# Summed tiles and shifted squares in the layer norms, one reciprocal for four head norms, and a new order in the inversion

**Profiler page.** The page is one execution under the profiler, slowest core; times in us unless marked ns, Lnnn a source line. Parts: engine busy times, 40 slices in busy tenths (PEclk is TensorE's granted clock), DMA queues, the critical chain, the costliest instruction groups (busy, mean ns, idle before and its releaser), DMA issues.

```text
span 2885.0 us, 37636 instructions
## 1 busy us (share of the span) xinstructions
PE 2714.5 (94%) x15676; PEld 2150.7 (75%) x15676; DVE 1524.9 (53%) x2185; ACT 1023.8 (35%) x1520; POOL 18.3 (1%) x38
## 2 busy tenths in 40 slices
PE   7999799989999999899999999999998788999997
PEld 4756476668888778677788887888875487788886
DVE  5975647565334653544642447424465766553344
ACT  3344335443223354124422234222345422432222
POOL 0100000000000000000000000000000000000000
PEclk9999999999999998899999999999999999899998
DMA  7721021113232221001223232233232100132322
GB/s 298 264 84 56 32 88 59 59 59 99 91 107 77 91 85 44 30 30 59 83 88 108 92 91 88 93 97 102 79 96 66 59 3 3 59 110 84 112 78 71
DMA packets 71304, 243.38 MB, mean 84 GB/s; under 512 B 7904, under 2 KB 8160, under 8 KB 70112
## 3 DMA queue, kind: packets, MB, share of 16 engines
q1 hardware_dynamic: 66240, 222.11, 24.1%
q0 software_dynamic: 4896, 18.88, 1.8%
HBM read 238.86 MB, written 2.10 MB: 84 GB/s over the span
## 4 chain that ended last, share of the span: by engine, by line
PE 87%; DVE 6%; ACT 3%; issue 2%; DMA 1%; SPq 0%; ACTq 0%; DVEq 0%
PE bank L398 86%; ACT work L1423 1%; DVE work L1996 1%; DMA work<-w_ada 1%; PE bank L582 1%; DVE work L2107 1%; ACT weights_high L1458 1%; DVE weights_low L2013 1%; DVE rstd L2003 0%; DVE residual L1996 0%; DVE work L2130 0%; ACT normed L1423 0%; ACT silu_gate L1423 0%; ACT L1423 0%; PE bank L1181 0%
## 5 line engine op out<-in xcount | busy, mean ns | idle before, releaser
L398 PE MATMUL bank<-normed,weights_high 128*128 128x512 f32 x4848 | 1546.2, 400 | 37.7 <-ACT normed L1423 37.7
L398 PEld LDWEIGHTS bank<-normed,weights_high 128*128 128x128 f32 x4848 | 917.1, 191 | 267.3 <-issue 81.1
L398 PE MATMUL bank<-normed,weights_low 128*128 128x512 f32 x2424 | 957.4, 395 | 0.0
L1458 ACT ACTIVATE weights_high<-ring 128x1024 fp32r<-128x1024 f32 (+2 forms) x431 | 420.7, 979 | 911.7 <-PE bank L398 911.4
L2013 DVE TENSOR_TENSOR weights_low<-ring,weights_high 128x1024 fp32r<-128x1024 f32 (+2 forms) x431 | 484.0, 1126 | 467.5 <-ACT weights_high L1458 464.3
L398 PEld LDWEIGHTS bank<-normed,weights_low 128*128 128x128 f32 x2424 | 463.2, 191 | 98.5
L398 PE MATMUL bank<-hidden,weights_high 128*128 128x512 f32 x1408 | 433.4, 389 | 0.0
L398 PEld LDWEIGHTS bank<-hidden,weights_high 128*128 128x128 f32 x1408 | 264.3, 188 | 54.9
L2262 DVE TENSOR_TENSOR silu_gate<-bank,rstd 128x512 f32<-128x512 f32 x176 | 120.8, 690 | 329.1 <-PE bank L398 329.1
L398 PE MATMUL bank<-hidden,weights_low 128*128 128x512 f32 x704 | 273.9, 389 | 0.0
L398 PE MATMUL bank<-work 64*64 64x64 f32 (+6 forms) x1600 | 146.1, 314 | 7.3 <-ACT work L1423 3.5
(11 more groups left out here) (231 smaller groups left out, 1858.8 us busy)
## 6 DMA issues: line engine op xcount, KB each, us to landing
ring<-w_k SPq DMA_DIRECT2D x303, 512.0 KB, 3.4
ring<-w_d SPq DMA_DIRECT2D x64, 384.0 KB, 3.0
ring<-w_d SPq DMA_DIRECT2D x64, 320.0 KB, 2.9
work<-w_ada POOLq DMA_DIRECT2D x32, 512.0 KB, 6.0
work<-w_shift SPq DMA_DIRECT2D x4, 1024.0 KB, 12.4
work<-w_ada SPq DMA_DIRECT2D x7, 512.0 KB, 19.0
constants<-cst_in SPq DMA_DIRECT2D x1, 2176.0 KB, 19.9
residual<-x_in SPq DMA_DIRECT2D x4, 512.0 KB, 6.1
```

What stands on the lines that cost most here:

```text
L398: return pe.matmul(o, lhsT, rhs, start=start, stop=stop, skip_group_check=True)
L1458: nc.scalar.activation(WH[:, u % SPLIT, 0:w], RING[:, u % SLOTS, 0:w], ACT.Copy).then_inc(unit_high, 1)
```

**Old kernel.**

| what | value |
| --- | --- |
| time, median of 3 (lowest, highest) | 2886.54 us (2885.61, 2889.53) |
| the profiled execution: its own time, its span | 2886.83 us, 2885.0 us |
| TensorE matmul busy | 2714.5 us (94%) |
| VectorE busy | 1524.9 us (53%) |
| ScalarE busy | 1023.8 us (35%) |
| mean granted TensorE clock | 0.966 |
| the chain that ended last | TensorE 87%, VectorE 6%, ScalarE 3%, issue 2%, DMA 1% |

**Reference program.**

```python
def _layer_norm(x, eps):
    mu = jnp.mean(xf, axis=-1, keepdims=True)
    xc = xf - mu
    var = jnp.mean(xc * xc, axis=-1, keepdims=True)
    return (xc * lax.rsqrt(var + eps)).astype(x.dtype)

def first_block(...):
    for l in range(DEPTH):                     # DEPTH 2, x is 512 tokens x 1024 features, fp32
        mod = c @ w_ada[l] + b_ada[l]
        shift, scale, gate = jnp.split(mod, 3, axis=-1)
        h = _layer_norm(x, LN_EPS) * (1.0 + scale[:, None, :]) + shift[:, None, :]
        proj = h @ w_in[l]                     # 2816 features
        q, k, v, g_a, cu, cb, cc, g_c, fu, g_f = jnp.split(proj, split_idx, axis=-1)
        q = _axial_rope(_rms_norm(q.reshape(b, s, N_Q_HEADS, HEAD_DIM), q_gain[l]), row_ang, col_ang)
        k = _axial_rope(_rms_norm(k.reshape(b, s, N_KV_HEADS, HEAD_DIM), k_gain[l]), row_ang, col_ang)
        y_attn = _attention(q, k, v) * jax.nn.silu(g_a)
        y_conv = cb * _short_conv(cc * cu, conv_w[l]) * jax.nn.silu(g_c)
        y_four = _fourier(fu, f_mix[l]) * jax.nn.silu(g_f)
        y = jnp.concatenate([y_attn, y_conv, y_four], axis=-1) @ w_out[l]
        x = _layer_norm(DEEPNORM_ALPHA * x + (1.0 + gate[:, None, :]) * y, LN_EPS) * ln_g[l] + ln_b[l]
    return x

# second_block, two rounds: SwiGLU, a mixer, SwiGLU, each between RMS norms. The mixer of the
# even round holds a gated delta rule in chunks of 64 tokens:
    sol = lax.linalg.triangular_solve(L + jnp.eye(C, dtype=L.dtype), rhs,
                                      left_side=True, lower=True, unit_diagonal=True)
```

**Modification.**

- Start: the weights of the shift part of the modulation are loaded behind three weight units instead of ahead of two; VectorE sums the eight input tiles, and one fp32 matmul makes the mean; all matmuls of the shift rows come behind those of the mean square.
- Norm behind the output projection ("pln"): VectorE adds up the tiles as they are evicted, half of the features give a provisional shift (one fp32 matmul in the middle of a unit), squares are taken of the shifted tiles under the projection, and behind it one matmul gives the mean and one the last squares; the variance is the mean square less the squared offset.
- Norm ahead of the input projection of layer 1: squares are taken about the mean of the bias vector, tile by tile, on ScalarE, which now also adds the bias; VectorE adds them up.
- Head norms: four of the five write their sums to 32 rows each of one bank, so that one square root and one reciprocal serve four; four "pick" matmuls spread the result; the rotation takes a stream shuffle on VectorE in place of five fp32 matmuls.
- Modulation weights: four chunks a unit in units 0 to 7 instead of three a unit and the rest in units 13 to 15.
- Inversion: the multiplications by the decay and the turns of the values are placed behind the steps of a level.

```diff
 ROPED = (K0, Q0, Q0 + 1, Q0 + 2, Q0 + 3)
...
-            for i in range(4):
-                sp.dma_start(BIG[:, 32 + 4 * i:36 + 4 * i, :], w_shift[:, 4 * i:4 * i + 4, :]).then_inc(shift_in[i], 16)
-
...
-            for u in range(2):
+            for u in range(LEAD):
                 load(u, "k", u)
+            for i in range(4):
+                sp.dma_start(BIG[:, 32 + 4 * i:36 + 4 * i, :], w_shift[:, 4 * i:4 * i + 4, :]).then_inc(shift_in[i], 16)
             sp.dma_start(BIG[:, 22:24, :], c_in).then_inc(c_copies_in, 16)
             for u in range(KT):
                 sp.dma_start(scale_chunk(u), w_ada[0][:, 2 * u:2 * u + 2, :]).then_inc(scale_in[u], 16)
-            for u in range(2, SLOTS):
-                load(u, "k", u)
+            load(LEAD, "k", LEAD)
...
-                        spread(norm)
+                    if midway and k == 4:
+                        midway()
                     ins = product(o, wh[:, col(k)], wl[:, col(k)], hs(x), ls(x), x == 0, x == count - 1)
...
             def layer_norm(norm, after):
-                mean_over_features(norm, "mean", lambda k: X[:, k, :], PS[6], after)
                 if norm == ("ln", 0):
-                    for i in range(2):
-                        shift_rows(i)
-                mean_over_features(norm, "ms", lambda k: tile(k), PS[7], lambda k: act_done("sq", norm, k))
+                    pe.wait_ge(*dve_done("xsum"))
+                    step(mm(PS[6][:], cst("onesD"), tile(0)), "mean", norm)
+                    mean_over_features(norm, "ms", lambda k: tile(k), PS[7], lambda k: act_done("sq", norm, k))
+                elif norm[0] == "ln":
+                    mean_over_features(norm, "mean", lambda k: X[:, k, :], PS[6], after)
+                    pe.wait_ge(*dve_done("qsum", norm))
+                    step(mm(PS[7][:], cst("onesD"), tile(0)), "ms", norm)
+                else:
+                    pe.wait_ge(*dve_done("qsum", norm))
+                    mm(PS[7][:], cst("onesD"), tile(0), stop=False)
+                    pe.wait_ge(*act_done("sq", norm, 6))
+                    mm(PS[7][:], cst("onesD"), tile(6), start=False, stop=False)
+                    pe.wait_ge(*dve_done("rsum", norm))
+                    step(mm(PS[6][:], cst("onesD"), tile(17)), "mean", norm)
+                    pe.wait_ge(*act_done("sq", norm, KT - 1))
+                    step(mm(PS[7][:], cst("onesD"), tile(7), start=False), "ms", norm)
...
+                        elif j >= FILLING:
+                            pe.wait_ge(*dve_done("rn", l, 3))
...
                 def rms(i):
                     pe.wait_ge(*act_done("rsq", l, i))
-                    step(mm(PS[6][:], cst("blk64"), tile(17 + i)), "rms", l, i)
-
-                def rot(i):
-                    pe.wait_ge(*dve_done("rn", l, i))
-                    if i:
-                        pe.wait_ge(*dve_done("rotated", l, i - 1))
-                    step(mm(PS[7][:], cst("perm"), tile(ROPED[i])), "rot", l, i)
+                    if i < 4:
+                        ins = mm(PS[6][32 * i:32 * i + 32, :], cst("blk64")[:, 32:96:2], tile(17 + i))
+                    else:
+                        ins = mm(PS[7][:], cst("blk64"), tile(17 + i))
+                    step(ins, "rms", l, i)
+
+                def pick(i):
+                    if i < 2:
+                        pe.wait_ge(*dve_done("roots", l))
+                        pe.wait_ge(*act_done("rsd", l, 4))
+                    else:
+                        pe.wait_ge(*dve_done("rn", l, i - 2))
+                    step(mm(PS[6 + i % 2][:], cst("pick")[:, col(i)], tile(17)), "pick", l, i)
 
...
-                        rot(j - K0 - 3)
+                    if j in (V0, V0 + 1):
+                        pick(2 * (j - V0))
+                        pick(2 * (j - V0) + 1)
 
                 def fill(p, i):
...
+                def mean_of_four():
+                    pe.wait_ge(*dve_done("rsum4", ("pln", l)))
+                    step(mm(PS[6][:], cst("onesD"), tile(16)), "mean4", ("pln", l))
+
...
                     nx(1, level)
-                    if level <= 3:
-                        decay_query_key(level)
-                    elif level == 4:
-                        turn_delta_values(0)
-                    else:
-                        turn_delta_values(2)
                     if level % 2:
                         part(u, 4, 6)
                     else:
                         part(u, 0, 2)
+                    if level == 5:
+                        turn_delta_values(1)
                     xnx(0, level)
                     xnx(1, level)
-                    if level == 4:
-                        turn_delta_values(1)
-                    elif level == 5:
-                        turn_delta_values(3)
+                    if level <= 3:
+                        decay_query_key(level)
+                    else:
+                        turn_delta_values(2 * level - 8)
                     if level % 2:
                         part(u, 6, KT)
                         u += 1
                     else:
                         part(u, 2, 4)
+                turn_delta_values(3)
 
                 for c in range(NCH):
...
             pe.wait_ge(start_in, 16)
+            step(mm(PS[5][:, 0:KT], cst("onesD"), VEC[:, VCOL["lnb"]:VCOL["lnb"] + KT]), "lnb")
             for l in range(DEPTH):
...
+                act.wait_ge(*dve_done("var", norm))
+                a(RSTD[:, 0, :], tile(19), ACT.Sqrt, "sd", norm, bias=v("eps5"), chain=False)
+
+            def shifted_squares(k, l):
+                act.wait_ge(*dve_done("xs", ("pln", l), k))
+                a(tile(k), tile(8 + k), ACT.Square, "sq", ("pln", l), k, chain=False)
+
+            def residual_norm(l):
+
+                norm = ("pln", l)
+                shifted_squares(KT - 1, l)
+                act.wait_ge(*dve_done("off", norm))
+                a(tile(19), tile(19), ACT.Square, "off", norm, chain=False)
+                variance_root(norm)
+
+            def biased(l, k):
+
+                act.wait_ge(*dve_done("xn", ("pln", l), k))
+                a(X[:, k, :], X[:, k, :], ACT.Identity, "x", l, k, bias=v("lnb", 8 * l + k), chain=False)
+
+            def following_norm(l):
+
+                norm = ("ln", l)
+                for k in range(KT):
+                    biased(l - 1, k)
+                    if k:
+                        act.wait_ge(*act_done("x", l - 1, k - 1))
+                        a(tile(k - 1), X[:, k - 1, :], ACT.Square, "sq", norm, k - 1, bias=SHIFT[:, 0:1], chain=False)
+                act.wait_ge(*act_done("x", l - 1, KT - 1))
+                a(tile(KT - 1), X[:, KT - 1, :], ACT.Square, "sq", norm, KT - 1, bias=SHIFT[:, 0:1], chain=False)
+                act.wait_ge(*pe_done("mean", norm))
+                a(tile(18), PS[6][:], ACT.Square, "off", norm, bias=SHIFT[:, 0:1], chain=False)
+                variance_root(norm)
+
             def high(u):
...
+                        l = int(name[8])
+                        if j == 4:
+                            act.wait_ge(*pe_done("mean4", ("pln", l)))
+                            a(tile(18), PS[6][:], ACT.Copy, "mean4", ("pln", l), scale=2.0, chain=False)
+                            shifted_squares(0, l)
+                            shifted_squares(1, l)
+                        elif j == 5:
+                            for k in (2, 3, 4):
+                                shifted_squares(k, l)
+                        elif j == 6:
+                            shifted_squares(5, l)
+                            shifted_squares(6, l)
+                        elif j == 7:
+                            root_table()
...
                 for j in range(K0, FILLING):
+                    if j == V0 - 1:
+                        act.wait_ge(*pe_done("rms", l, 3))
+                        a(tile(17), PS[6][:], ACT.Sqrt, "rsd", l, 0, bias=v("eps6"), chain=False)
+                    elif j == V0:
+                        act.wait_ge(*pe_done("rms", l, 4))
+                        a(tile(21), PS[7][:], ACT.Sqrt, "rsd", l, 4, bias=v("eps6"), chain=False)
                     evict(j, ACT.Copy)
...
 
-            def layer_norm(norm, l, first):
+            def bias_mean():
+
+                dve.wait_ge(*pe_done("lnb"))
+                d(ve.reduce_sum(SHIFT[:, 1:2], PS[5][:, 0:KT], AX_X))
+                d(ve.tensor_scalar(SHIFT[:, 0:1], SHIFT[:, 1:2], -1.0 / KT, None, ALU.mult), "lnb", chain=False)
+
+            def normed_input(l, after):
+
+                for k in range(KT + 1):
+                    if k < KT:
+                        d(stt(tile(8 + k), tile(8 + k), MOD[:, l, 8 + k:9 + k], RSTD[:, 1, :], ALU.mult, ALU.mult),
+                          "t", f"first{l}", k, chain=False)
+                    if k:
+                        dve.wait_ge(*act_done("t", f"first{l}", k - 1))
+                        d(stt(H[:, KT + k - 1, :], tile(7 + k), MOD[:, l, k - 1:k], H[:, k - 1, :].bitcast(F32),
```

(242 more changed lines are left out.)

28 lines of the change are left out of this document (12 added, 16 removed).

**Outcome.** Change in run time: -0.41%.

| | before | after |
| --- | --- | --- |
| time, median of 6 | 2886.07 us | 2874.81 us |
| ratio, 95% interval | | 0.9959, [0.9949, 0.9969] |
| the profiled execution: its time, its span | 2886.83, 2885.0 us | 2870.33, 2868.5 us |
| TensorE matmul busy | 2714.5 us | 2682.8 us |
| VectorE busy | 1524.9 us | 1548.2 us |

A forecast was written before the change was run, and what follows sets the result against it. TensorE has work for 94% of the span, so only its standstills or norms alone can give time. Terms 8 + 8 + 6 + 10 - 4 + 5 = 33 us, held back to 31, gave 2856 us, range 2841 to 2871.

The forecast's parts named there:

- the norms and the start: First norm's start, norms between the layers and norm behind layer 1: savings of 8, 8 and 6 us.
- the head norms with the modulation chunks: Layer 0's input projection: 10 us from vanished VectorE waits, less 4 us for more DMA demand.
- the inversion: In the inversion, decay multiplications hold TensorE for 6.8 us and more; 5 us counted as saved.
- three reciprocals and the late chunks go, so these waits should vanish: 10 us: Layer 0's input projection: TensorE's waits of 6.0 and 3.9 us on VectorE should vanish, saving 10 us.
- less 4 us for DMA: Layer 0's input projection: four modulation chunks a unit ask more of saturated DMA, which may give 4 us back.
- The start: Projection's first product near 42 us instead of 48.6, at the full clock: 8 us saved.
- Between the layers: From the output projection's last product, 35 us against 45.6 before, less 3 us for a slower clock: 8 us saved.
- Behind layer 1: The norm behind layer 1 loses both sums of 7.15 us and regains some short steps: 6 us saved.

**Why the prediction was wrong.**

The forecast was 2856 us, a gain of 30; measured were 11.3. The direction was right. Added up in the forecast's own terms, the norms and the start should have given 22 us and gave 14.2; the head norms with the modulation chunks should have given 6 and cost 14.2; the inversion should have given 5 and gave 12.2. The second missed by 20 us and is the step that failed; that the other two misses, 8 us down and 7 us up, nearly cancel is luck.

**The main cause.** The change is a net gain because of the inversion: its stretch fell from 69.1 to 56.9 us, and with the new order alone in the old kernel 17.6 us less were measured in all (13.6 to 21.9). The new norms and the new start are worth about as much again: with them alone the first feed-forward layer started at 598.7 us instead of 612.9. The new head norms and the denser modulation chunks take those 14.2 us back, so that in the changed kernel this layer starts at 612.9 us again.

**The step that failed: "three reciprocals and the late chunks go, so these waits should vanish: 10 us", less 4 us for DMA.** It was a net gain of 6 us in the forecast and is a loss of 14.2. The waits did not vanish: in the changed kernel TensorE waits for the softmax for 6.6 us in layer 0 (6.0 before) and for 6.9 us in layer 1 (none before). I counted the work that VectorE loses, and not where the rest of it stands. Before, each head norm had its reciprocal and rotation under a unit of the projection. Afterwards the sums of four heads must be complete before anything starts, so one more reciprocal, and three of five rotations, move to the opening of the attention, where TensorE soon stands still without the first softmax. Each rotation also has four VectorE instructions instead of three (2.8 us instead of 2.1), since the shuffle comes on top. VectorE's timeline of the changed kernel at the opening of the attention in layer 1 (start us, us, what; idle before and its releaser):

```profile
445.61 1.23 DVE L2090 TENSOR_TENSOR weights_low<-ring,weights_high 128x1024 fp32r<-128x1024 f32 x1 [1.72 <-ACT weights_high L1516]
446.75 3.35 DVE L2288 RECIPROCAL work<-work 128x512 f32<-128x512 f32 x1
450.13 0.75 DVE L2073 SCALAR_TENSOR_TENSOR work<-work,vectors 128x512 f32<-128x512 f32 x1
450.92 0.69 DVE L2321 TENSOR_REDUCE softmax_stats<-bank 128x1 f32<-128x512 f32 x1
...
452.51 0.72 DVE L2294 STREAM_SHUFFLE work<-work 128x512 f32<-128x512 f32 x1
453.27 0.69 DVE L2295 TENSOR_TENSOR work<-work,constants 128x512 f32<-128x512 f32 x1
...
455.52 0.49 DVE L2329 TENSOR_SCALAR work<-work,softmax_stats 128x512 f32<-128x512 f32 x1
```

and TensorE's:

```profile
443.94 1.13 PE L398 MATMUL bank<-work 64*128 64x512 f32 x4
447.94 1.13 PE L398 MATMUL bank<-work 64*128 64x512 f32 x4
456.06 1.12 PE L603 MATMUL bank<-constants,work 128*128 128x128 f32 x4 [5.40 <-DVE work L2329]
```

The scores stand ready from 445.1 us on; the first row maximum is read at 450.92, behind a weight split and a reciprocal whose result no score needs before the thirteenth of the attention's sixteen steps. In the kernel before, there was no wait at the same place:

```profile
448.75 1.13 PE L398 MATMUL bank<-work 64*128 64x512 f32 x4
452.76 1.13 PE L398 MATMUL bank<-work 64*128 64x512 f32 x4
455.31 0.60 PE L582 MATMUL bank<-constants,work 128*128 128x128 f32 x4
```

I had put the two waits of 6.0 and 3.9 us in layer 0 down to the reciprocals and the late chunks together. Layer 1 ran the same five reciprocals with no such wait; that comparison, in the trace of before, would have shown that the reciprocals do not make these waits without the chunks, and that taking three away wins nothing in layer 1. Three runs bear the cause out. Moving only the fifth reciprocal up cut the wait from 5.4 to 1.4 us and the attention of layer 1 from 101.3 to 97.3 us; spreading the last three rotations too brought it to 94.8, and the start of the feed-forward layer to 603.4 us; the old head norms brought it to the old 92.7, with the kernel at 2864.7 us. The Trainium skill, "PSUM — Partial Sum Buffer", section "Engine vs sequencer instructions", says that the queues of ScalarE and VectorE are strictly first in, first out. The trace agrees: the row maximum waited its turn for 5.8 us with its scores ready.

**The denser chunks.** I allowed 4 us for them. With the chunks as before and all else changed, the feed-forward layer started 4.6 us earlier; with the old head norms in place as well, the denser chunks cost 5.2 us (a start at 603.9 us against 598.7). In the first of these runs the input projection of layer 0 was 6.1 us shorter and its attention 2.1 us longer. So the size was nearly right, and the reason was: a wait for DMA, with the weight split of the next unit behind it in VectorE's order. VectorE in the changed kernel:

```profile
95.80 1.28 DVE L2254 SCALAR_TENSOR_TENSOR work<-work,vectors 128x1024 f32<-128x1024 f32 x1 [1.73 <-DMA work<-w_ada]
...
97.21 1.22 DVE L2090 TENSOR_TENSOR weights_low<-ring,weights_high 128x1024 fp32r<-128x1024 f32 x1
```

TensorE waited 3.45 us for that split, until 98.5 us.

**The start: 8 us forecast, 1.6 measured.** The first product of the projection was to come near 42 us and at the full clock. It came at 46.96 us instead of 48.59, and the granted clock read 0.50 from 47 to 52 us, as it had from 48.6 to 54.2 before. VectorE's timeline, changed kernel:

```profile
28.47 3.49 DVE L2090 TENSOR_TENSOR weights_low<-ring,weights_high 128x1024 fp32r<-128x1024 f32 x3 [7.59 <-ACT weights_high L1516]
31.89 3.34 DVE L2080 RECIPROCAL rstd<-rstd 128x512 f32<-128x512 f32 x1
35.27 1.28 DVE L2254 SCALAR_TENSOR_TENSOR work<-work,vectors 128x1024 f32<-128x1024 f32 x1
```

The mean square began 4.8 us earlier (17.4 against 22.2 us) and was done only 2.5 us earlier (26.8 against 29.3), since its first records ran slowly. Windows of the changed kernel (us; busy of TensorE and its records; granted clock; DMA share, GB/s):

```profile
17.42:20.42 3.00, 3.00 (x4) 1.00 1.00 423
22.00:26.70 4.70, 4.70 (x12) 1.00 1.00 405
```

TensorE had stood still for 9.7 and 1.5 us just before; in the old kernel it was busy from 6.6 us on. Then three weight splits stand ahead of the reciprocal, which began at 31.9 us instead of 30.1, and behind it come 9.8 us of modulation products, as before. I took the number of TensorE's matmuls for the limit; from the mean square on it was the sum of VectorE's work.

**Between the layers: 8 us forecast, 9.6 measured, less 2.2** under the output projection, where the matmul of the provisional mean takes 1.1 us and waits 0.9. Behind layer 1, 6 forecast, 4.4 measured, less 0.5 to 2.0 in the same way. The mechanism was right: of the four sums of sixteen records between the layers one is left, paced by ScalarE's bias and squares. TensorE's timeline of the changed kernel:

```profile
324.50 8.77 PE L398 MATMUL bank<-residual,constants 128*128 128x512 f32 x14 [11.76 <-ACT residual L1446]
333.53 1.13 PE L398 MATMUL bank<-residual,constants 128*128 128x512 f32 x2 [0.26 <-ACT residual L1446]
335.67 1.13 PE L398 MATMUL bank<-work,constants 128*128 128x512 f32 x2 [1.01 <-DVE work L2182]
```

The first two lines are the sum of sixteen records for the second norm's mean, the third is one matmul of two records where its mean square had sixteen.

**The inversion: 5 us forecast, 12.2 measured.** The waits on the decay multiplications were 6.8 us in three and 2.9 us in a fourth, and all of them went. Another 2.8 us were a slow stretch behind one of the four, with the granted clock at 0.50 from 1208 to 1212 us: there a sequence of matmuls took 7.2 us that took 4.4 us behind the first wait. One new wait of 0.4 us came, ahead of the first solve. I had halved the waits, expecting others to take their place.

**What to carry to other kernels.**

When a change shares one expensive operation among several items, list where the items that remain will stand in the queue of the engine, and what stands right behind them: the items that are not shared can end up in the most urgent place, and an engine that works in order makes urgent work wait for work that nobody needs yet. If a kernel runs the same stage twice, compare both passes before blaming an operation for a wait; what one pass has and the other has not is the first suspect. In a chain of short dependent matmuls a wait can cost more than its length, as one of four did here, so unrelated work that another engine must finish first belongs behind the step and not ahead of it.

**What the runs showed of the hardware.**

- After one wait of 2.85 us eight 128x128 matmuls took 2.07 us instead of 1.16 and sixty-four 64x64 matmuls 2.81 us instead of 2.08, with the granted clock at 0.50. After another wait of 2.85 us, and after two of 1.99 us, the matmuls ran as fast as without a wait, at 1.00.
- A full-width reciprocal on VectorE takes 3.35 us, a subtraction or product of the same 128x512 elements 0.69, so one reciprocal is worth a whole rotation (2.8 us) and more.
- The stream shuffle of 128x512 fp32 elements took 0.72 to 0.74 us, about as long as a product of two tiles (0.69). It comes on top of the rotation's three other instructions; what it saves is TensorE's matmul. The Trainium skill, "VectorE: DVE Perf Modes", section "The perf-mode tier table (the rule you actually need)", gives about 2400 ns for 2048 elements of bf16; an estimate from that page for 512 elements is a quarter, 0.6 us, and the trace, at 0.72, is a little above it.
- The first norm's sixteen records of the mean square took 9.4 us in the changed kernel and 7.1 before. In the changed kernel, behind 9.7 and 1.5 us in which TensorE stood still, four records filled the first 3.00 us, 0.75 us each, and twelve the last 4.70 us, 0.39 each. The granted clock reads 1.00 for both, but the first clock entry of that trace is at 21.9 us, so the reading ahead of it rests on no entry; a slow clock there fits the records but is not shown.
